# The gates of an expert retrieval, multiplied in on ScalarE instead of VectorE

**Profile.** How to read it: one execution, slowest core, us unless ns; L and a number is a source line. 1 busy time by engine, 2 the same in 40 slices (tenths; PEclk the granted TensorE clock), 3 DMA queues, 4 the chain that set the end, 5 groups by cost and what they waited for, 6 DMA issues and landing times.

```text
span 4125.5 us, 52308 instructions
## 1 busy us (share of the span) xinstructions
PE 3007.1 (73%) x18524; PEld 1628.9 (39%) x18524; DVE 2676.5 (65%) x6304; ACT 1043.7 (25%) x2490; POOL 2333.8 (57%) x2218
## 2 busy tenths in 40 slices
PE   7888677867967876677777767866786787675646
PEld 4335334623633543444345333522452345242402
DVE  0333865876686587648668765876587658764764
ACT  0111322232231223213222312242224121312121
POOL 0000676477467547535763776577647764775465
PEclk9999787978988888788788998878887888797858
DMA  6654999999999999898999999999999999999998
GB/s 253 229 181 167 394 395 395 398 391 390 410 390 399 404 378 375 330 373 343 405 401 373 361 405 395 410 395 407 398 406 392 405 399 385 394 373 354 352 342 331
DMA packets 361988, 1513.43 MB, mean 367 GB/s; under 512 B 44888, under 2 KB 47064, under 8 KB 341216
## 3 DMA queue, kind: packets, MB, share of 16 engines
q0 software_dynamic: 316480, 1151.48, 72.1%
q1 hardware_dynamic: 39056, 301.71, 18.5%
q10 hardware_dynamic: 6192, 56.91, 3.7%
HBM read 1490.75 MB, written 21.22 MB: 366 GB/s over the span
## 4 chain that ended last, share of the span: by engine, by line
PE 28%; DVE 26%; DMA 23%; issue 10%; POOL 8%; ACT 3%; SPq 0%; DVEq 0%; ACTq 0%; POOLq 0%
DMA vbuf<-in_peer_v,idxs 14%; DVE ubuf L1222 8%; PE ACC L1507 6%; DMA ubuf<-in_peer_u,idxs 5%; PE B L1485 5%; POOL ubuf L558 4%; POOL vbuf L567 4%; PE ACC L1248 3%; PE B L1472 2%; PE B L1288 2%; DMA W<-in_w_big 1%; PE ACC L1513 1%; PE B L1263 1%; PE B L1295 1%; DVE J L1078 1%
## 5 line engine op out<-in xcount | busy, mean ns | idle before, releaser
L558 POOL DMA_INDIRECT ubuf<-in_peer_u,idxs x1088 | 1174.9, 1080 | 1248.1 <-issue 695.6
L1507 PE MATMUL ACC<-vbuf,diag 64*64 64x512 f32 x4096 | 1238.3, 717 | 641.2 <-DMA vbuf<-in_peer_v,idxs 504.1
L567 POOL DMA_INDIRECT vbuf<-in_peer_v,idxs x1088 | 1141.1, 1049 | 513.1 <-issue 305.3
L1222 DVE CUSTOM_DVE_ANT_0 ubuf<-ubuf,h2p 128x1024 f32<-128x1024 f32 x960 | 1145.5, 1222 | 259.2 <-DMA ubuf<-in_peer_u,idxs 258.7
L1509 PE MATMUL ACC<-vbuf,diag 64*64 64x512 f32 x4096 | 1238.1, 718 | 0.0
L1507 PEld LDWEIGHTS ACC<-vbuf,diag 64*64 64x64 f32 x4096 | 278.9, 152 | 1348.9 <-issue 603.6
L766 ACT ACTIVATE diag<-ident,a 128x128 f32<-128x128 f32 x1024 | 355.2, 394 | 1074.4 <-DVE a L1177 1031.8
L774 ACT ACTIVATE a<-a 128x2 f32<-128x2 f32 x544 | 110.4, 203 | 905.7 <-DVE a L1222 890.2
L1288 PE MATMUL B<-hT,W 128*128 128x128 f32 x2560 | 307.8, 283 | 19.9 <-DMA W<-in_w_big 15.6
L1288 PEld LDWEIGHTS B<-hT,W 128*128 128x128 f32 x2560 | 301.0, 199 | 50.4 <-issue 25.9
L1485 PEld LDWEIGHTS B<-hT,W 128*128 128x128 f32 x2560 | 293.8, 195 | 36.1 <-issue 32.0
(11 more groups left out here) (268 smaller groups left out, 3631.2 us busy)
## 6 DMA issues: line engine op xcount, KB each, us to landing
W<-in_w_big SPq DMA_DIRECT2D x110, 2048.0 KB, 10.6
ubuf<-in_w_ada ACTq DMA_DIRECT2D x16, 2048.0 KB, 8.4
ubuf<-in_peer_u,idxs POOLq DMA_INDIRECT x1088
vbuf<-in_peer_v,idxs POOLq DMA_INDIRECT x1088
vbuf<-in_w_ada ACTq DMA_DIRECT2D x8, 2048.0 KB, 8.1
W<-in_w_misc SPq DMA_DIRECT2D x10, 1056.0 KB, 8.6
J<-dram_mod SPq DMA_DIRECT2D x10, 1024.0 KB
J<-dram_mod SPq DMA_DIRECT2D x10, 512.0 KB
```

Of the source, the lines that this page charges most:

```text
L558: g.indirect_dma_start(out=ubuf[:, i % R, e % G, :], out_offset=None, in_=ins["peer_u"], in_offset=off).then_inc(u_in[e % SLOTS_UV], 16)
L567: g.indirect_dma_start(out=vbuf[:, v // G % R, v % G, :], out_offset=None, in_=ins["peer_v"], in_offset=off).then_inc(v_in[v % SLOTS_UV], 16)
L1222: last = V.tensor_tensor_reduce(row, row, h2s[u], 1.0, 0.0, ALU.mult, ALU.add, a4[:, i % R, 0, j:j + 1])
L1507: T.matmul(ACC[0][rows, :], diag[rows, i % R, j, rows], vbuf[rows, i % R, j, 0:512], start=first, stop=done, skip_group_check=True)
```

**Timings so far.**

| | before |
|---|---|
| time, median of three | 4114.63 us |
| the profiled execution's own time | 4127.26 us |
| its span | 4125.5 us |
| TensorE busy | 3007.1 us (73%) |
| VectorE busy | 2676.5 us (65%) |
| GpSimd busy | 2333.8 us (57%) |
| ScalarE busy | 1043.7 us (25%) |
| moved by DMA | 1513.43 MB, mean 367 GB/s |
| chain of waits, shares of the span | PE 28%, DVE 26%, DMA 23%, issue 10%, POOL 8%, ACT 3% |

**Reference program.**

```python
def block(args):
    xt, it, gt = args
    a = jnp.einsum('td,tkd->tk', xt.astype(f32), u_tab[it].astype(f32))
    a = jax.nn.gelu(a, approximate=False) * gt
    return jnp.einsum('tk,tkd->td', a, v_tab[it].astype(f32))
```

**Change tried.** VectorE's function `gated` is taken out. ScalarE, behind the gelu of a round, waits for that gelu's own semaphore and writes the two gated columns itself, one activation for each column with the gate column as its scale. `diagonals` and its wait stay as they are. VectorE's `step` had waited, through `gated(i - 1)`, for the gelu of round `i - 1`; it now waits for the gelu of round `i - 4`, which read the buffer that it is to overwrite.

```diff
@@ ScalarE, step(i)
                 A.activation(a4[:, i % R, 1, :], a4[:, i % R, 0, :], ACT.Gelu).then_inc(gelu_sb, 1)
+                act.wait_ge(gelu_sb, i + 1)
+                for j in range(G):
+                    last = A.activation(a4[:, i % R, 2, j:j + 1], a4[:, i % R, 1, j:j + 1], ACT.Copy,
+                                        scale=gates[:, u % 2, G * k + j:G * k + j + 1])
+                last.then_inc(ag_sb, 1)
                 if k == LAG and u == DUES - 1:
...
@@ VectorE
-            def gated(i):
-
-                u, k = ROUNDS[i]
-                dve.wait_ge(gelu_sb, i + 1)
-                V.tensor_tensor(a4[:, i % R, 2, :], a4[:, i % R, 1, :], gates[:, u % 2, G * k:G * k + G],
-                                ALU.mult).then_inc(ag_sb, 1)
...
@@ VectorE, step(i)
-                if i:
-                    gated(i - 1)
+                if i >= R:
+                    dve.wait_ge(gelu_sb, i - R + 1)
                 for j in range(G):
...
@@ VectorE, behind the last round
             closing(step, final)
-            gated(len(ROUNDS) - 1)
             finish(DUES - 1)
```

**After the run.** Change in run time: +2.1%.

The changed kernel takes 4201.03 us (median of four runs, 4196.11 to 4219.91) against 4117.45 us for the kernel before in the same comparison: the ratio is 1.0209 with a 95% interval of 1.0182 to 1.0237, about 84 us slower. The profiled execution's span is 4198.0 us.

The account below looks back on a forecast made before the run. The prediction took the DMA transfers to bound the kernel once the retrieval runs. Of at most 40 us to be had it counted 16 us: 4114.6 - 16 = about 4098 us, with a range from 4055 to 4130 us.

Parts of the forecast that it names:

- The step that failed: Retrieval: transfers bound the kernel, so most of VectorE's freed 242 us becomes a longer wait for the same transfers.
- The DMA share of 0.95 to 1.01: DMA engines from 800 to 3600 us, at 359 to 401 GB/s: read as the retrieval's bound.
- the 242 us freed on VectorE: VectorE: 86.3 us of 544 multiplications and 155.8 us waiting for the gelu go; little lies on the end-setting path.
- The prediction's own way to a loss: ScalarE's PSUM copies start later; a sixth of 544 rounds passing on 0.4 us gives about 4150 us; slower: 0.19.
- The two copies on ScalarE: ScalarE: 1,088 single-column copies at an estimated 203 ns each add 221 us of work, plus one gelu wait per round.
- VectorE's 86.3 us of multiplication: VectorE: the change takes off 544 multiplications, 86.3 us of the 242 us freed.
- ScalarE's 1027.2 us for the multiplications: ScalarE's wait before building the diagonals: 1027.2 us would end, so diagonals can be ready earlier.
- Freed VectorE time: VectorE, already waiting 253.4 us for gathered rows: most freed time becomes a longer wait for the same transfers.
- The shorter waits for diagonals: TensorE's weight loads waited 181.6 us for diagonals, which can be ready earlier after the change.
- The small gain of 16 us: Stretches with transfers at 0.95: at most 40 us available, a third to a half counted; faster by over 0.2%: 0.54.

**Why the prediction was wrong.**

**What the change did to the time.** The kernel is 84 us slower because VectorE lost the small pause ahead of the dot products of each round, and GpSimd's gathers are held behind dot products that follow on without one. The gathers' time on GpSimd rose from 2316.0 to 2439.0 us, the rate of the transfers fell from 396 to 385 GB/s from 800 to 1200 us, and both VectorE and TensorE waited longer for gathered rows. Two copies of one column ahead of each round, useless in themselves, brought the changed kernel from 4201.03 to 4102.65 us, and the gathers to 2261.0 us. That the lost pause is the cause is shown by this.

How a held gather turns into later rows is shown only in part. With GpSimd evenly slower by at most some 65 us the kernel before lost 22 us, while the 123 us of the change went with 84 us lost. Rows of held gathers are not the reason for the difference: with VectorE's wait put back in the changed kernel, two neighbouring gathers of over 1.9 us occurred once and not 39 times, but its gathers still took 61 us more than before and the time was still 61 us longer. TensorE's granted clock also fell, from 0.843 to 0.829 of full speed as the mean of the profiled executions, and its busy time rose from 3007.1 to 3051.6 us for the same matmuls. TensorE's share of the chain of waits fell, from 28% to 24%, so this is hardly where the loss comes from; but no run separates it.

**The step that failed** is the one that took the transfers as the bound and concluded that freed VectorE time could only become a longer wait for the same transfers. The DMA share of 0.95 to 1.01 was read as a limit that could not get worse. In the two stretches where it had stood at 1.00 and 1.01 (800 to 1200 and 2800 to 3200 us) it read 0.99 and 1.00 after the change, at 3% fewer bytes per second: a share near 1 does not say that the engines move all they can. And what VectorE's pauses are worth to the gathers' issuing on GpSimd was put at nothing, though the page before had a sign of it: 1080 and 1049 ns on average, where an undisturbed gather takes 937 ns, so that some 278 us of GpSimd's 2316 us were already time beyond that, 197 us of it in gathers that began while a dot product ran. In place of a mere longer wait, the 242 us freed on VectorE (86.3 us of multiplying, 155.8 us of waiting) brought 123 us more in the gathers, and later rows.

The Trainium skill, page "SBUF — State Buffer", says in its section "Who interferes with whom" that a VectorE instruction with two SBUF inputs contends with a GpSimd instruction that reads SBUF, and in "SBUF: two separate sides" that the one that starts first blocks the other fully. The traces agree for a gather that comes second: the dot product reads two tiles in SBUF, the gather reads its indices there, and a gather that begins 0.04 us after a dot product takes 1.98 us in place of 0.94. They do not show it the other way round: where a gather got in first, the dot product took 1.28 us instead of 1.22, and did not wait for the whole gather. Which port or interface is behind it, no run here shows.

**The prediction's own way to a loss**, copies of PSUM that ScalarE makes later because of the extra work, was the wrong one. With that work, two copies and a wait behind each gelu, alone added to the kernel before, the time was 4123.79 us, ratio 1.0002, and the changed kernel with the tiny copies has the same extra work and is faster than the kernel before.

**Terms of the sum.** The two copies on ScalarE were taken at 203 ns each after the gelu's row and take 287 ns, 261.0 us instead of 221, but the term cost nothing. The page "ScalarE: Activation LUTs" of the Trainium skill, section "What ACT_TABLE_LOAD costs", adds about 93 ns for each pointer operand, which about fits the 84 ns (the gate is the copy's pointer scale). VectorE's 86.3 us of multiplication were partly hidden: its busy time fell by 49.8 us (2676.5 to 2626.7), mainly since a multiplication of 0.16 us overlapped the start of the next dot product by half. Of the waits, ScalarE's 1027.2 us for the multiplications did end, but only moved: its wait for the dot products grew from 782.7 to 1682.7 us (600 to 4000 us). Freed VectorE time did become waiting for gathered rows, as forecast (253.4 to 449.6 us in the same stretch), but for rows that came later. The shorter waits for diagonals were right too, 181.6 to 77.0 us.

The small gain of 16 us that was forecast is not borne out by the changed kernel with the tiny copies, which is 18 us faster than the kernel before (4102.65 against 4120.49 us, ratio 0.9953 with an interval of 0.9938 to 0.9969). Its gathers also took 55 us less on GpSimd than those of the kernel before, and no run says how much of the 18 us is the freed VectorE and how much is the gathers.

**What to carry to other kernels.**

Before taking a bubble out of an engine, ask who uses it: here pauses of 0.13 to 0.36 us between VectorE's dot products were when GpSimd could start its gathers, and losing them cost 84 us. A mean above an instruction's usual time (1080 ns where most take 937) is a wait inside the instruction, and it belongs in the sum like an idle gap; look at what ran on the other engines when the long ones began. And a DMA share near 1 is not yet a bound: shares of 0.99 to 1.01 came with 385 to 403 GB/s here.

**What the hardware showed that was not expected.**

- A gather that began while a dot product ran, nearly always lasted as long as that dot product still had to run, and 0.81 us more: 1.99 us at 0.04 us behind its start, 1.63 at 0.4, 1.03 at 1.0 (medians of the gathers that began within 0.02 us of these, in the traces of before and after).
- A few hundredths of a microsecond decide who goes first. In the changed kernel with two one-column copies on VectorE ahead of each round, a gather began at 460.31, 0.02 us behind a dot product, took 0.93 us, and it was the dot product that took longer, 1.28 us instead of 1.22.
- The 0.81 us that a held gather still needs, and the 0.30 us to the next, nearly make up the 1.15 us between dot products, so where these stand back to back one held gather sets up the next to be held: around 850 us in the changed kernel three gathers in a row took 1.98 to 1.99 us each.
- Adding 544 pairs of one-column copies to VectorE made the changed kernel 98 us faster.
